# The last down projection with the activations as the stationary operand and the weights moving

## The edit

The down projection is computed with 128 tokens of `hid` as the stationary operand and 512 columns of weights moving, three matmuls for each pair of a contraction tile and a token half, into four PSUM banks with tokens on partitions. The squares are then summed along the free axis by ScalarE, and the gain is multiplied in from a broadcast tile `gb`, made by TensorE before the up projection. The result goes back to features on partitions by matmuls with a diagonal matrix that holds 1/rms of each token; `x` is added in the same PSUM group by a matmul with the identity. The first token half is turned back inside the last body, ahead of the last 9 matmuls of the second half. The last body of the up projection now goes by pairs of contraction tiles over its four output tiles, so that `whi` and `wlo` come free pair by pair.

```diff
-        mres = region.enter_context(nc.sbuf_tensor("mres", [P, KT, TOK], F32))
+        mt = region.enter_context(nc.sbuf_tensor("mt", [P, 2, D], F32))
+        gb = region.enter_context(nc.sbuf_tensor("gb", [P, D], F32))
+        diag = region.enter_context(nc.sbuf_tensor("diag", [P, 2, P], F32))
+        msum = region.enter_context(nc.sbuf_tensor("msum", [P, 2, 2], F32))
+        mbase = region.enter_context(nc.sbuf_tensor("mbase", [P, 2], F32))
+        mstd = region.enter_context(nc.sbuf_tensor("mstd", [P, 2], F32))
+        minv = region.enter_context(nc.sbuf_tensor("minv", [P, 2], F32))
...
+        def half_pieces(t, p):
+            return t.rearrange("p a (b k m) -> p (a b) k m", b=2, m=P)[:, :, 2 * p:2 * p + 2, :]
...
-            loads(B0["x2"], ALL_BODIES - B0["x2"])
-            for t in (0, 1, 6, 2, 3, 7, 4, 5):
-                if t < 6:
-                    sp.wait_ge(final, t + 1)
-                else:
-                    sp.wait_ge(final_pool, t - 5)
-                sp.dma_start(out[:, t, :], x[:, t, :]).then_inc(stored, 16)
-            sp.wait_ge(stored, 16 * KT)
+            loads(B0["x2"], B0["mdn"] - B0["x2"])
+            for j in range(8):
+                b, g, c = B0["mdn"] + j, 2 * (j // 4), j % 4
+                for h in range(2):
+                    sp.wait_ge(raw_loaded[h], 16 * b)
+                    sp.wait_ge(lo_ready, 4 * b - 6 if h == 0 and j < 2 else 4 * b - 4)
+                    at = chunk_offset(2 * B0["mdn"] + 4 * (g + h) + c)
+                    src = stream[at:at + 2 * P * PIECE].rearrange("(p n) -> p n", p=P)
+                    sp.dma_start(raw[:, (b % 2) * 2 + h, :], src).then_inc(raw_loaded[h], 16)
+            for t in range(2):
+                cols = slice(t * P, (t + 1) * P)
+                sp.wait_ge(final_act, t + 1)
+                sp.dma_start(out[:, 0:4, cols], x[:, 0:4, cols]).then_inc(stored, 16)
+                sp.wait_ge(final_dve, t + 1)
+                sp.dma_start(out[:, 4:8, cols], x[:, 4:8, cols]).then_inc(stored, 16)
+            sp.wait_ge(stored, 16 * 4)
...
-            keep_warm(3)
+            def gain_row(half):
+                for i in range(4):
+                    ins = pe.matmul(bank[ATT + 1 + half][:, i * P:(i + 1) * P],
+                                    vec("mpost", 4 * half + i).to_broadcast([P, P]), con("ident", P),
+                                    start=True, stop=True)
+                ins.then_inc(gain_rows, 1)
+            gain_row(0)
+            keep_warm(1)
             stat(NORM["post2"])
             spread(NORM["post2"])
-            keep_warm(4)
+            gain_row(1)
+            keep_warm(2)
             first_body("mup", xa, NORM["mpre"], split_lo, SPLIT["mpre"], ONE_BY_ONE)
-            rest("mup", xa)
-            for q in range(32):
-                g, c, m = q // 8, q // 2 % 4, q % 2
-                n, tile = 4 * B0["mdn"] + q, T0["mdn"] + 2 * g + m
-                pe.wait_ge(lo_ready, n + 1)
-                if q in (0, 6):
-                    pe.wait_ge(split_lo, SPLIT["hid2"] + (24 if q == 0 else 32))
-                if c == 0:
-                    pe.wait_ge(summed, tile - 3)
-                blocks(n % 4, hid, range(8 * c, 8 * c + 8), bank[tile % 4], c == 0, c == 3)\
-                    .then_inc(piece_done, 1)
-            stat(NORM["mpost"])
-            spread(NORM["mpost"])
+            def mup_body(i):
+                for p in range(4):
+                    pe.wait_ge(lo_ready, 4 * (B0["mup"] + 1 + i) + p + 1)
+                    pe.wait_ge(summed, T0["mup"] + 4 * (1 + i) + p - 3)
+                    blocks(p, xa, range(8), bank[p], True, True).then_inc(piece_done, 1)
+            repeat(pe, 6, mup_body)
+            last = B0["mdn"] - 1
+            for u, p in ((0, 0), (0, 1), (0, 2), (1, 0), (1, 1), (1, 2), (0, 3), (1, 3),
+                         (2, 0), (2, 1), (2, 2), (2, 3), (3, 0), (3, 1), (3, 2), (3, 3)):
+                if u == 0:
+                    pe.wait_ge(lo_ready, 4 * last + p + 1)
+                    pe.wait_ge(summed, T0["mdn"] - 4 + p - 3)
+                ins = blocks(p, xa, (2 * u, 2 * u + 1), bank[p], u == 0, u == 3, at=2 * u)
+                if p == 3:
+                    ins.then_inc(piece_done, 1)
+            def down(t, k, c, g, first, last):
+                dst = bank[4 + 2 * g + t]
+                cols = slice(t * P, (t + 1) * P)
+                pe.matmul(dst[:, :], hid[:, 8 * c + k, 0, cols], whi[:, :, k, :], start=first, stop=False)
+                pe.matmul(dst[:, :], hid[:, 8 * c + k, 0, cols], wlo[:, :, k, :], start=False, stop=False)
+                return pe.matmul(dst[:, :], hid[:, 8 * c + k, 1, cols], whi[:, :, k, :], start=False, stop=last)
+            def turn_out(t):
+                cols = slice(t * P, (t + 1) * P)
+                for half in range(2):
+                    pe.matmul(bank[2 * t + half][:, :], con("ident", P), x[:, 4 * half:4 * half + 4, cols],
+                              start=True, stop=False)
+                pe.wait_ge(mt_ready, 3 + t)
+                pe.wait_ge(diag_ready, t + 1)
+                for f in range(KT):
+                    ins = pe.matmul(bank[2 * t + f // 4][:, f % 4 * P:(f % 4 + 1) * P],
+                                    mt[:, t, f * P:(f + 1) * P], diag[:, t, :], start=False, stop=f % 4 == 3)
+                    if f % 4 == 3:
+                        ins.then_inc(turned_out, 1)
+            for j in range(8):
+                b, g, c = B0["mdn"] + j, j // 4, j % 4
+                if c in (0, 3):
+                    pe.wait_ge(split_lo, SPLIT["hid2"] + (24 if c == 0 else 32))
+                if j < 7:
+                    for p in range(4):
+                        pe.wait_ge(lo_ready, 4 * b + p + 1)
+                        for k in (2 * p, 2 * p + 1):
+                            for t in range(2):
+                                ins = down(t, k, c, g, c == 0 and k == 0, c == 3 and k == 7)
+                        ins.then_inc(piece_done, 1)
+                    continue
+                for t in range(2):
+                    for k in range(8):
+                        if t == 0 and k % 2 == 0:
+                            pe.wait_ge(lo_ready, 4 * b + k // 2 + 1)
+                        if t == 1 and k == 5:
+                            turn_out(0)
+                        ins = down(t, k, c, g, False, k == 7)
+                    ins.then_inc(down_done, 1)
+            turn_out(1)
...
+            def round_unit(b, p):
+                if p == 0:
+                    for h in range(2):
+                        act.wait_ge(raw_loaded[h], 16 * b + 16)
+                act.wait_ge(piece_done, 4 * b + p - 3)
+                at = (b % 2) * 2
+                act.activation(whi[:, :, 2 * p:2 * p + 2, :], half_pieces(raw[:, at:at + 2, :], p), ACT.Copy)\
+                   .then_inc(hi_ready, 1)
+            def square_sum(g, t):
+                if g == 1:
+                    act.wait_ge(msummed, t + 1)
+                act.activation(spill[:, 2 * t:2 * t + 2, :].rearrange("p a b -> p (a b)"), bank[4 + 2 * g + t][:, :], ACT.Square,
+                               accum_out=msum[:, t, g:g + 1]).then_inc(msummed, 1)
             squared_up(0)
-            repeat(act, 7, lambda i: squared_up(i + 1))
-            up_hi(31, 3)
-            for q in range(32):
-                n = 4 * B0["mdn"] + q
-                t = 2 * (q // 8) + q % 2
-                if q // 2 % 4 == 3:
-                    spill_tile(n, T0["mdn"] + t, (T0["mdn"] + t) % 4)
-                next_weights(n)
-                if q // 2 % 4 == 3:
-                    act.wait_ge(summed, T0["mdn"] + t + 1)
-                    square(t, NORM["mpost"], mres[:, t, :])
-                    if t >= 6:
-                        act.wait_ge(squared, 8 * NORM["mpost"] + t + 1)
-                        act.activation(mres[:, t, :], mres[:, t, :], ACT.Copy, scale=vec("mpost", t))\
-                           .then_inc(gained, 1)
-            rms(NORM["mpost"])
-            copy_spread(NORM["mpost"])
+            for half in range(2):
+                act.wait_ge(gain_rows, half + 1)
+                act.activation(gb[:, half * 512:(half + 1) * 512], bank[ATT + 1 + half][:, :], ACT.Copy)\
+                   .then_inc(gb_ready, 1)
+            repeat(act, 6, lambda i: squared_up(i + 1))
+            first = B0["mdn"]
+            up_hi(27, 3)
+            for p in range(4):
+                round_unit(first, p)
+            for p in range(4):
+                spill_tile(4 * first - 1, T0["mdn"] - 4 + p, p)
+            for p in range(4):
+                round_unit(first + 1, p)
+                up_hi(28 + p, p)
+            for b in range(first + 2, first + 8):
+                for p in range(4):
+                    round_unit(b, p)
+                    if b == first + 5 and p < 2:
+                        act.wait_ge(piece_done, 4 * (first + 4))
+                        square_sum(0, p)
+            for t in range(2):
```

(84 more changed lines are left out.)

## The program it belongs to

```python
def rms_norm(x, gain):
    xf = x.astype(jnp.float32)
    y = xf * lax.rsqrt(jnp.mean(xf * xf, axis=-1, keepdims=True) + NORM_EPS)
    return (y * gain.astype(jnp.float32)).astype(x.dtype)
...
        u = rms_norm(h, mlp_pre_norm[l])
        m = jnp.square(jax.nn.relu(u @ w_mlp_up[l])) @ w_mlp_down[l]
        h = h + rms_norm(m, mlp_post_norm[l])
```

## Baseline

| what | value |
|---|---|
| median of 3 runs | 1064.09 us (1062.48 to 1066.48) |
| span of the profiled execution | 1065.0 us |
| PE busy | 1009.8 us (95%) |
| DVE busy | 828.3 us (78%) |
| ACT busy | 644.0 us (60%) |
| POOL busy | 334.1 us (31%) |
| 900 to 960 us: PE, DVE busy | 60.00, 59.27 us |
| 1000 to 1030 us: PE, DVE busy | 30.00, 14.16 us |
| 1050 to 1065 us: PE, DVE busy | 3.32, 7.32 us, granted clock 0.61 |

### Profiler output for the unedited kernel

The page is one execution under the profiler, slowest core; times in us unless marked ns, Lnnn a source line. Parts: engine busy times, 40 slices in busy tenths (PEclk is TensorE's granted clock), DMA queues, the critical chain, the costliest instruction groups (busy, mean ns, idle before and its releaser), DMA issues.

```text
span 1065.0 us, 18333 instructions
## 1 busy us (share of the span) xinstructions
PE 1009.8 (95%) x5768; PEld 869.9 (82%) x5768; DVE 828.3 (78%) x1271; ACT 644.0 (60%) x1181; POOL 334.1 (31%) x288
## 2 busy tenths in 40 slices
PE   8999999999996699999999997999999989999995
PEld 7888888888885578888888885788888778888884
DVE  6998877767687668777675999777977779997443
ACT  6556766655565667666555676877585556655441
POOL 2431232311101522322200077722661435552111
PEclk9999999999998999999999999899999999999997
DMA  8675545555543025555555543453444434456521
GB/s 307 234 281 193 196 168 188 197 178 178 198 163 115 1 86 196 193 191 179 167 187 196 189 154 124 166 185 136 149 155 177 164 131 155 167 190 237 175 102 40
DMA packets 26554, 180.81 MB, mean 170 GB/s; under 512 B 3072, under 2 KB 4224, under 8 KB 6144
## 3 DMA queue, kind: packets, MB, share of 16 engines
q1 hardware_dynamic: 26496, 180.07, 47.8%
HBM read 179.01 MB, written 1.05 MB: 169 GB/s over the span
## 4 chain that ended last, share of the span: by engine, by line
PE 38%; DVE 11%; issue 6%; POOL 4%; ACT 2%; POOLq 0%; DVEq 0%; ACTq 0%
PE bank L384 24%; PE bank L386 12%; DVE wlo L1157 4%; POOL z L1762 4%; DVE xc L1467 2%; DVE z L1168 1%; ACT whi L750 1%; DVE z L1571 1%; DVE xb L1452 1%; DVE x L1577 1%; ACT spill L763 1%; DVE xb L1547 0%; DVE xa L1189 0%; DVE xc L1480 0%; PE bank L671 0%
## 5 line engine op out<-in xcount | busy, mean ns | idle before, releaser
L384 PE MATMUL bank<-xa,whi 128*128 128x512 f32 x1760 | 627.9, 400 | 12.3 <-DVE wlo L1157 8.3
L1157 DVE TENSOR_TENSOR wlo<-raw,whi 128x1024 fp32r<-128x1024 f32 (+1 forms) x336 | 417.7, 1244 | 105.4 <-ACT whi L750 101.9
L386 PE MATMUL bank<-xa,wlo 128*128 128x256 f32 x1760 | 493.2, 280 | 0.0
L384 PEld LDWEIGHTS bank<-xa,whi 128*128 128x128 f32 x1760 | 330.2, 188 | 95.6 <-DVE wlo L1157 11.2
L750 ACT ACTIVATE whi<-raw 128x1024 fp32r<-128x1024 f32 (+2 forms) x336 | 350.6, 1044 | 75.3 <-PE bank L386 69.6
L386 PEld LDWEIGHTS bank<-xa,wlo 128*128 128x128 f32 x1760 | 332.4, 189 | 0.3
L763 ACT ACTIVATE spill<-bank 128x256 f32<-128x256 f32 x292 | 109.5, 380 | 184.1 <-PE bank L386 183.4
L384 PE MATMUL bank<-hid,whi 128*128 128x512 f32 x608 | 213.7, 394 | 0.2 <-DVE wlo L1157 0.2
L386 PE MATMUL bank<-hid,wlo 128*128 128x256 f32 x608 | 171.9, 283 | 0.0
L1168 DVE TENSOR_TENSOR z<-bank,spill 128x256 f32<-128x256 f32 x228 | 95.3, 418 | 56.4 <-ACT spill L763 54.7
L384 PEld LDWEIGHTS bank<-hid,whi 128*128 128x128 f32 x608 | 114.2, 188 | 26.9 <-DVE wlo L1157 0.5
(11 more groups left out here) (200 smaller groups left out, 866.7 us busy)
## 6 DMA issues: line engine op xcount, KB each, us to landing
raw<-in_stream SPq DMA_DIRECT2D x158, 1024.0 KB, 4.8
raw<-in_stream SPq DMA_DIRECT2D x8, 768.0 KB, 4.3
bias<-in_bias SPq DMA_DIRECT2D x1, 3072.0 KB, 12.7
raw<-in_stream SPq DMA_DIRECT2D x4, 512.0 KB, 8.0
x<-in_x SPq DMA_DIRECT2D x2, 512.0 KB, 5.7
out<-x SPq DMA_DIRECT2D x8, 128.0 KB, 2.0
cons<-in_cons SPq DMA_DIRECT2D x1, 640.0 KB, 9.7
vecs<-in_vecs SPq DMA_DIRECT2D x1, 77.0 KB, 2.0
```

What stands on the lines that cost most here:

```text
L384: pe.matmul(dst[:, :], whi[:, slot, at + i, :], X[:, k, :, :], start=first and i == 0, stop=False)
L386: ins = pe.matmul(dst[:, 0:TOK], wlo[:, slot, at + i, :], X[:, k, 0, :], start=False, stop=last and i == len(tiles) - 1)
L1157: dve.tensor_tensor(wlo[:, p, 0:kts, :].rearrange("p k m -> p (k m)"), src, whi[:, p, 0:kts, :].rearrange("p k m -> p (k m)").bitcast(F32) ...
```

## On the chip

Change in run time: +0.35%.

The changed kernel takes 1067.83 us (median of 20 runs, 1064.03 to 1070.64) against 1063.69 us for the kernel before (20 runs): ratio 1.0035, 95% interval 1.0025 to 1.0046, so about 3.7 us slower. The profiled executions differ by less, 1066.9 us to 1065.0 us of span.

The account below looks back on a forecast made before the run. The down projection was taken as bound by TensorE, its matmuls starting without gaps. Gains of 3 and 6 us against losses of 3.7 and 4 us left about one microsecond saved: 1063 us, range 1058 to 1068 us.

Parts of the forecast that it names:

- The waits for the second and third tile: Last up body: pieces asked for 0.7 and 1.4 us after its start, rests ready at 952.0 and 954.8 us; about 4 us lost.
- the joint's cost: Last up body, before the down projection: only the two waits for VectorE's rests were counted, about 4 us lost.
- 384 matmuls of 512 columns for 256 pairs of 512 and 256: Down projection: same columns streamed, 85 to 88 us against about 90 us, so 2 to 4 us saved.
- The distance between starts: Down projection on TensorE: each 512-column matmul was taken at 0.22 to 0.23 us, without gaps.
- Turning the first token half ahead of the last products: TensorE, ahead of the last down products: work counted as 16 times 0.23 us, 3.7 us lost.
- The shorter end: From last product to end of span: some 8 us instead of 14 us, a gain of 6 us.
- a way to the other side: Down projection and joint: weights stream no faster than pairs' average and conversion falls behind, 5 us more waiting, about 1069 us.

## Afterwards

### Why the prediction was half right and came out on the wrong side

The forecast was 1063 us, one microsecond faster, in a range of 1058 to 1068 us. The kernel took 1067.83 us against 1063.69 us before: within 0.2 us of the upper end of the range, and slower where faster was forecast.

The main cause: the last body of the up projection was put in an order that asks for the second and third weight tile 0.7 and 1.4 us after the first, and VectorE, which works without a gap there, delivers one every 2.8 us. With the old tile-by-tile order in that body and everything else of the change kept, the kernel took 1062.18 us (ratio 0.9978) where the change as made took 1067.83 us (1.0035). The joint between the two projections, from the start of that body to the first product of the down projection, cost 6.3 us in the trace, more than the 4.0 us that the rest of the change wins.

- The waits for the second and third tile were forecast from VectorE's rows of before, which the change does not touch, at about 4 us. They measured 3.95 us. It was also right that nothing behind them gives the time back.
- The step that failed: the joint's cost was taken as those waits alone. After the first wait and two pairs of products, 0.1 us into the second wait, the granted clock of TensorE fell to 0.50 and stayed there for 6.8 us, and eight pairs of matmuls took 5.14 us in place of 2.82 us. With the two waits filled by idle matmuls the clock stayed at 1.00, the joint was 2.1 us shorter and the kernel took 1064.67 us. This 2.3 us had no term in the sum. The Trainium skill (TensorE: Matmul & The Clock Gate, section "HAM oscillation — how this bites in real kernels") tells of waits for DMA after which the matmuls run at half clock, and prices it as throttled time times one half. Products ran in about 4.7 us of the stretch at half clock; an estimate by that rule is 2.3 us, and the trace agrees with its 2.3 us.
- The second step that failed, a mis-sized term: 384 matmuls of 512 columns for 256 pairs of 512 and 256 were to save 2 to 4 us (90 less 85 to 88 us is 2 to 5), and 3 went into the sum. They took 89.3 us and not 85 to 88 us, against 90.3 us before: 1.0 us saved. The distance between starts was taken as 0.22 to 0.23 us, with the 0.22 us read from two rows; over the whole projection it is 0.233 us, and 0.01 us times 384 is 3.8 us. Before, a pair of 768 columns took 0.353 us, which is 0.235 us for 512 of them: the same number of columns took almost the same time.
- Turning the first token half ahead of the last products was counted as a loss of 3.7 us, from 0.23 us for each 128 columns, and measured 3.4 us, 0.21 us each. Moved behind the last product it cost the same: 100.3 us from the first product of the projection to the end, against 100.4 us.
- The shorter end was put at a gain of 6 us and measured 6.4 us: 7.6 us from the last product to the end of the span, where it was 14.0 us.
- The prediction had named a way to the other side: moving weights that stream no faster than the pairs' average, and a conversion by pairs that falls behind, with another 5 us of waiting at the joint, for about 1069 us (its own terms, 1063 + 3 + 5, make 1071 us). The first came true, 0.233 us against 0.235 us. The second did not: the down projection began 0.12 us after the start of the last up matmul, without a wait, and what the joint cost beyond the forecast was clock.

Put together, the forecast was 4 + 3.7 − 3 − 6 = −1.3 us; the two traces show 6.3 + 3.4 − 1.0 − 6.4 = +2.3 us from the first product of the up projection on. The measured ratio of 1.0035 is 3.7 us, with an interval of 2.7 to 4.9 us. Of the 1.4 us between, the choice of execution is at least a part: the profiled one of before spans 1065.0 us, more than the median time of its kernel, 1063.69 us, and the one of after 1066.9 us, less than its own 1067.83 us. Single executions of one kernel spread over 7 us; where in the kernel they differ stays open.

### What to carry to other kernels

Before reordering the work of one engine, write down when each input becomes ready in the schedule of the engine that makes it; an order that frees buffers earlier may ask for inputs earlier than a saturated producer can give them. Price a wait on the matrix engine with the clock behind it as well as the gap: here 3.95 us of waiting brought 2.3 us more. For matmuls that run without gaps, take the cost of one as a whole stretch divided by its count, not as the distance of two rows.

### What the runs showed of the hardware that was not expected

The same wait need not have the same clock behind it. At the start of the up projection every one of these kernels waits about 2.0 us for its first tile. The clock of the next microseconds fell in the kernel with the tile order and stayed at 1.00 in the one that also turns late, though both run the same instructions there. In the changed kernel it fell too (0.50 at 868 to 870 us), in the kernel before it did not. Windows of the first of the two:

```profile
866.00:868.00 2.00, 2.00 (x7) 1.71 (x7) 2.00 (x4) 0.78 (x3) 0.97 (x2) 0.50 0.41 172
868.00:870.00 2.00, 2.00 (x9) 1.70 (x9) 2.00 (x5) 1.44 (x4) 0.96 (x2) 0.67 0.00 0
```

And of the second:

```profile
866.00:868.00 2.00, 1.97 (x10) 1.61 (x11) 2.00 (x5) 1.27 (x4) 1.05 (x2) 1.00 0.92 389
868.00:870.00 2.00, 1.99 (x12) 1.50 (x11) 2.00 (x5) 0.88 (x3) 0.79 (x2) 1.00 0.00 0
```

So the program does not decide alone whether the clock falls after such a wait. Here the fall cost nothing that shows: from the first up product to the first down product it is 94.7 us in the kernel where it fell and 94.9 us in the other. How much of the spread between executions comes from it was not measured.

Weights moving in four separate runs of 128 columns cost nothing extra that shows: 0.233 us for 512 columns, about what the contiguous activations took before (0.22 to 0.24 us between starts).
